# Serving an expert's overflow tokens while its weights are in place: one further block of 32 tokens worked into the expert's own body

## The chip, the cores and the metric

The kernel runs on one core of one Trainium2 chip. The metric is the device time of one execution in microseconds (us). The time before is the median of three runs; one more execution was profiled.

## The reference

A decoder block of one layer for one sequence of 256 tokens with 1024 features, all in float32. Two token mixers and a residual come first; what matters here is the routed expert network behind them:

```python
def moe_ffn(h, router_w, router_b, w_gate, b_gate, w_up, b_up, w_down, b_down):
    logits = (h @ router_w + router_b).astype(jnp.float32)
    top_v, top_i = lax.top_k(logits, EXPERT_TOP_K)          # 4 of 32
    top_w = jax.nn.softmax(top_v, axis=-1)
    comb = jnp.sum(jax.nn.one_hot(top_i, N_EXPERTS, dtype=jnp.float32) * top_w[..., None], axis=-2)
    y = jnp.zeros_like(h)
    for e in range(N_EXPERTS):
        gt = jnp.minimum(h @ w_gate[e] + b_gate[e], SWIGLU_LIMIT)
        up = jnp.clip(h @ w_up[e] + b_up[e], -SWIGLU_LIMIT, SWIGLU_LIMIT)
        hid = (up + 1) * gt * jax.nn.sigmoid(SWIGLU_ALPHA * gt)
        y = y + comb[..., e:e + 1] * (hid @ w_down[e] + b_down[e])
    return y
```

Each of the 32 experts has three matrices of 1024x1024 float32 (4.19 MB each). 256 tokens choose 4 experts each, so an expert has 32 tokens on average; how many it really has is known only when the router has run.

## The kernel before, in words

The mixers and the router take the first 350 us or so. Then come the experts, written out one after the other, in pairs p = 0 to 15 with two experts e = 2p and 2p+1.

**Tokens.** An expert serves its first 64 tokens (SLOTS) in its own body. Two one-hot matrices of 128x64 (P1, PW), which VectorE makes from the places POS and the weights COMB, gather the tokens on TensorE (`gather`, L1460, for both experts of the pair at once) and later add the result back (`combine`, L1468, 128x512 products that accumulate in four banks of PSUM).

**One expert's body** on TensorE: `project("gate")` (L1487: eight steps of two column halves, 64 tokens as the stationary operand in 64 columns of the array, 512 columns moving; L1489 the bias), with the first expert of a pair then `combine` of the pair before and two transposes (L1452); `project("up")` in two halves of 256 columns each; the transposes of the hidden values (L1497); `down` (L1504). A float32 product shows as two instructions in the trace. VectorE and ScalarE clamp, take the sigmoid and multiply between them (L1050 to L1058, L667), ScalarE copies gathered tokens and hidden values out of PSUM (L660, L673), VectorE writes the output (`gated_out`, L1016 and L1019).

**Weights.** SyncE's queue loads the 96 matrices in order into a ring of four slots, in halves of 2.1 MB (`load_half`, L380). Matrix m goes where matrix m - 4 was, so the slot of expert e's gate takes the upper matrix of expert e+1, the slot of its upper matrix takes the down matrix of e+1, and that of its down matrix the gate of e+2. `reload` waits for three things: the first half of the old matrix was used (FIRST_HALF), the further turns of that expert were done with it (FURTHER), and, for the second half, that all of it was used (DONE):

```python
                sp.wait_ge(FIRST_HALF[kind], e + 1)
                sp.wait_ge(FURTHER[kind], turns[0])
                load_half(m // 3, m % 3, m % 4, 0)
                sp.wait_ge(DONE[kind], e + 1)
                load_half(m // 3, m % 3, m % 4, 1)
```

**Further turns.** VectorE counts, ahead of the experts, for each one how many blocks of 64 tokens it has beyond the first, and lists the running sum (TAKEN, TURNS, semaphore turns_listed). Behind each expert's body, TensorE, VectorE and ScalarE each load two registers from the list and branch (`branch_if_further`) if there is a turn to do. The code of the turns stands at the end of each engine's program (`further_turns`, a loop over the turns): places less 64, one-hots (L1092, L1096), gather (L1460), ScalarE's copies (L694, L695), gate, up and down products with the same matrices, which are still held in the ring, output to lmask_t, combine. After it, a jump back.

Of the kernel before, what the change touches and what calls it, by code (L numbers as in the profile page):

```python
# [39 lines left out]
MORE = T // SLOTS - 1  # L40
MAX_TURNS = T * TOPK // SLOTS
# [65 lines left out]
def block_kernel(nc, A, out, scratch):  # L107
    ctx = ExitStack()
    with ctx:
# [24 lines left out]
        scr = sb("scr", KC * 32)[:, :].rearrange("p (k m) -> p k m", k=KC)  # L134
# [112 lines left out]
        TAKEN = QK_t[:, 1680:1776].rearrange("p (t e) -> p t e", t=MORE)  # L247
        TURNSF, TURNS = QK_t[:, 1776:1809], QK_t[:, 1812:1845].bitcast(I32)
        xeF = modrow[:, 256:768].rearrange("p (k s) -> p k s", k=KC)
        P1F, PWF = (modrow[:, o:o + 256].rearrange("p (a s) -> p a s", a=TT) for o in (768, 1024))  # L250
        PWTF, OUTF = modrow[:, 1280:1536], lmask_t[:, 0:1024]
        PWT = VM_t[:, 0:512].rearrange("p (b t) -> p b t", b=2)

# [42 lines left out]
        def branch_if_further(engine, name, e):  # L296

            engine.wait_ge(sem["turns_listed"], 1)
            first, end = turns_of(engine, e)
            branched_at[name, e] = nc.cur_bb  # L300
            engine.br_cond(end > first, f"{name}_further{e}", f"{name}_next{e}")
            nc.switch_body(f"{name}_next{e}", valid_engines=[engine.engine])

        @contextmanager
        def further_turns(engine, name, e):
# [232 lines left out]
        def _(act):  # L538
# [116 lines left out]
            for i in range(PAIRS // 2):  # L655
                for pp in range(2):
                    p = 2 * i + pp
                    for b in range(2):
                        act.wait_ge(sem["gather_full"], 2 * p + b + 1)
                        nc.scalar.activation(xe[:, pp, 4 * b:4 * b + 4].rearrange("p k s -> p (k s)"), PS[:, 1 + b, :], ACT.Copy).then_inc(sem["gather_read"], 1)  # L660
                    if p == 0:
                        act.wait_ge(sem["combT_full"], 1)
                        nc.scalar.activation(PWT[0:NE, 1, :], PS[0:NE, 3, 0:T], ACT.Copy).then_inc(sem["combT_ready"], 1)  # L663
                    for k in range(2):
                        e = 2 * p + k
                        act.wait_ge(sem["t1_ready"], e + 1)
                        nc.scalar.activation(sg, t1, ACT.Sigmoid, scale=ALPHA).then_inc(sem["sg_ready"], 1)  # L667
                        if k == 0:
                            act.wait_ge(sem["pt_full"], p + 1)
                            nc.scalar.activation(PWT[:, pp, :], PS[:, 3, 0:T], ACT.Copy).then_inc(sem["pt_read"], 1)  # L670
                        for h in range(2):
                            act.wait_ge(sem["hidT_full"], 2 * e + h + 1)
                            nc.scalar.activation(hidT[:, 2 * h:2 * h + 2, :].rearrange("p q s -> p (q s)"),  # L673
                                                 PS[:, 0, T * h:T * h + T], ACT.Copy).then_inc(sem["hidT_read"], 1)
                        branch_if_further(act, "act", e)
# [15 lines left out]
            for e in range(NE):  # L691
                with further_turns(act, "act", e) as c:
                    act.wait_ge(sem["ov_gather"], c)
                    nc.scalar.activation(PWTF, PS[:, 0, 0:T], ACT.Copy)  # L694
                    nc.scalar.activation(xeF, PS[:, 1:3, :].rearrange("p b (k t) -> p (b k) t", t=P)[:, :, 0:SLOTS], ACT.Copy).then_inc(sem["ov_copied"], 1)  # L695
                    act.wait_ge(sem["ov_t1"], c)
                    nc.scalar.activation(sg, t1, ACT.Sigmoid, scale=ALPHA).then_inc(sem["ov_sg"], 1)
                    act.wait_ge(sem["ov_hidT"], c)
                    nc.scalar.activation(hidT.rearrange("p q s -> p (q s)"), PS[:, 0, :], ACT.Copy).then_inc(sem["ov_hidTc"], 1)
# [4 lines left out]
        def _(dve):  # L704
# [317 lines left out]
            dve.sem_inc(sem["up_read"], 1)  # L1022
            gathering_of(0, 0)
# [90 lines left out]
        def _(pe):  # L1114
# [398 lines left out]
            for i in range(PAIRS // 2):  # L1513
                for pp in range(2):
# [7 lines left out]
                    for k in range(2):  # L1522
# [21 lines left out]
                        if k:  # L1544
                            pe.wait_ge(sem["up_read"], 4 * p + 3)
# [69 lines left out]
```

## Time and profile before

| | |
|---|---|
| median of three runs | 1322.08 us (1322.0 to 1324.59) |
| profiled execution | 1323.31 us, span 1321.6 us |
| TensorE products busy | 1215.0 us, 92% of the span |
| VectorE / ScalarE busy | 26% / 11% |
| granted TensorE clock, mean | 0.985 |
| moved by DMA | 467.36 MB, mean 354 GB/s |
| expert weights | 192 halves of 2.1 MB, issued on SyncE's queue |

The span is what the profile sees from the first to the last instruction. Rows of the trace carry start and length in us, the engine, the line, what is written and read, and in brackets the idle time ahead of it with what ended it. PEld is the load of the stationary operand, which runs beside the products.

### The profile page before, as it was taken

Reading aid. Unit: us, or ns where it says so; the run is one execution under the profiler, and the core shown is the slowest. Engines: PE = TensorE matmul, PEld = TensorE weight load, DVE = VectorE, ACT = ScalarE, POOL = GpSimd, SP = SyncE. Lnnn points to the kernel's source line nnn. Section 1 sums busy time; section 2 is a strip of 40 time slices with the busy share of each in tenths; the row PEclk is TensorE's granted clock in tenths of the full one; section 3 lists DMA queues with packets and bytes.
Section 4 is the critical chain, followed back from the end, with each engine's and each line's share of the span. In section 5 each row is a group of like instructions: output and inputs, shape, how many; then the busy total and the mean of one; then the engine's idle time right before and its main releaser. Section 6 shows DMA issues by size and latency. Waiting matters only on the chain.

```text
span 1321.6 us, 18765 instructions
## 1 busy us (share of the span) xinstructions
PE 1215.0 (92%) x8149; PEld 677.3 (51%) x8149; DVE 339.3 (26%) x611; ACT 145.8 (11%) x263; POOL 56.5 (4%) x122
## 2 busy tenths in 40 slices
PE   3999999999999999997989898897899999989896
PEld 2887678766545445443444434354354455434442
DVE  2263533547512211111121111121122111211112
ACT  0241311012110000010000000000000000000002
POOL 6000120120000000000000000000000000000000
PEclk9999999999999999998999999998999999999998
DMA  9934443569589999999999999993999999999994
GB/s 338 338 120 141 153 166 132 189 236 387 222 348 425 425 426 422 424 425 427 425 426 425 426 424 423 425 425 137 418 426 423 425 424 426 424 427 424 427 424 191
DMA packets 65696, 467.36 MB, mean 354 GB/s; under 512 B 4230, under 2 KB 6208, under 8 KB 32836
## 3 DMA queue, kind: packets, MB, share of 16 engines
q1 hardware_dynamic: 64324, 461.83, 85.1%
q0 software_dynamic: 1280, 4.21, 1.0%
q8 instruction: 69, 1.13, 0.4%
q14 instruction: 23, 0.19, 0.0%
HBM read 464.96 MB, written 1.06 MB: 353 GB/s over the span
## 4 chain that ended last, share of the span: by engine, by line
PE 70%; DMA 24%; DVE 2%; ACT 2%; issue 1%; SPq 0%; POOL 0%; DVEq 0%; POOLq 0%
PE PS L1487 25%; DMA ring<-in_exp_w_up 22%; PE PS L1504 13%; PE PS L1192 10%; PE PS L1460 5%; PE PS L1468 2%; PE PS L1412 2%; DMA ring<-in_w_ada 2%; PE PS L1339 1%; PE PS L1497 1%; PE PS L1137 1%; PE PS L1189 1%; PE PS L1399 1%; PE PS L1489 1%; PE PS L1328 1%
## 5 line engine op out<-in xcount | busy, mean ns | idle before, releaser
L1487 PE MATMUL PS<-ring,GAB_t 128*64 128x256 f32 (+1 forms) x3072 | 477.8, 460 | 37.6 <-DMA ring<-in_exp_w_up 31.4
L1487 PEld LDWEIGHTS PS<-ring,GAB_t 128*64 128x64 f32 x3072 | 225.6, 139 | 256.4 <-issue 143.6
L1504 PE MATMUL PS<-ring,PR_t 128*64 128x512 f32 x1056 | 241.0, 598 | 18.8 <-ACT PR_t L673 18.1
L1504 PEld LDWEIGHTS PS<-ring,PR_t 128*64 128x64 f32 x1056 | 78.6, 137 | 138.5 <-issue 130.5
L1192 PE MATMUL PS<-hT_t,ring 128*128 128x256 f32 x608 | 137.9, 383 | 0.6 <-DVE hT_t L761 0.6
L1192 PEld LDWEIGHTS PS<-hT_t,ring 128*128 128x128 f32 x608 | 113.4, 190 | 18.8 <-issue 2.5
L1056 DVE TENSOR_SCALAR PR_t<-PS 128x256 f32<-128x256 f32 x64 | 27.2, 424 | 251.9 <-PE PS L1489 251.9
L1050 DVE TENSOR_SCALAR PR_t<-PS 128x512 f32<-128x512 f32 x32 | 22.1, 691 | 253.4 <-PE PS L1489 253.4
L1016 DVE TENSOR_TENSOR PR_t<-PS,GAB_t 64x512 f32<-64x512 f32 x32 | 21.9, 683 | 208.7 <-PE PS L1504 208.7
L673 ACT ACTIVATE PR_t<-PS 128x256 f32<-128x256 f32 x64 | 24.5, 383 | 373.3 <-PE PS L1497 373.3
L1460 PEld LDWEIGHTS PS<-QK_t,hT_t 128*128 128x128 f32 x512 | 58.4, 192 | 12.7 <-issue 12.2
L1460 PE MATMUL PS<-QK_t,hT_t 128*128 128x128 f32 x512 | 61.4, 278 | 0.3 <-DVE QK_t L998 0.3
L1468 PE MATMUL PS<-PR_t,VM_t 128*128 128x512 f32 x128 | 59.2, 605 | 0.5 <-ACT VM_t L663 0.5
L667 ACT ACTIVATE WG<-PR_t 128x512 f32<-128x512 f32 x32 | 20.1, 630 | 315.1 <-DVE PR_t L1050 315.1
L523 POOL CAST selb<-eye 96x64 bf16<-96x64 f32 x32 | 6.6, 233 | 896.6 <-PE PS L1460 896.5
L1058 DVE SCALAR_TENSOR_TENSOR WG<-PR_t 128x256 f32<-128x256 f32 x64 | 39.5, 617 | 2.2
L1468 PEld LDWEIGHTS PS<-PR_t,VM_t 128*128 128x128 f32 x128 | 23.0, 189 | 33.1 <-issue 32.4
L1137 PE MATMUL PS<-ring,scr 128*32 128x256 f32 x384 | 26.4, 430 | 9.0 <-DMA ring<-in_w_ada 9.0
L1497 PEld LDWEIGHTS PS<-ident_t,WG 128*128 128x128 f32 x132 | 13.3, 140 | 40.5 <-issue 38.3
L1489 PE MATMUL PS<-PR_t,selb 96*64 96x256 bf16 (+1 forms) x198 | 32.4, 316 | 0.0
L660 ACT ACTIVATE GAB_t<-PS 128x512 f32<-128x512 f32 x32 | 19.1, 597 | 111.1 <-PE PS L1460 111.1
L1497 PE MATMUL PS<-ident_t,WG 128*128 128x128 f32 x132 | 28.6, 300 | 1.9 <-DVE WG L1106 1.9
(299 smaller groups left out, 748.3 us busy)
## 6 DMA issues: line engine op xcount, KB each, us to landing
ring<-in_exp_w_gate SPq DMA_DIRECT2D x64, 2048.0 KB, 31.2
ring<-in_exp_w_down SPq DMA_DIRECT2D x64, 2048.0 KB, 28.4
ring<-in_exp_w_up SPq DMA_DIRECT2D x64, 2048.0 KB, 30.0
ring<-in_w_ada SPq DMA_DIRECT2D x12, 2048.0 KB, 8.9
ring<-in_w_in SPq DMA_DIRECT2D x10, 2048.0 KB, 14.4
ring<-in_w_out SPq DMA_DIRECT2D x2, 2048.0 KB, 11.2
ring<-in_w_branch_b SPq DMA_DIRECT2D x1, 2048.0 KB, 14.2
ring<-in_w_branch_a SPq DMA_DIRECT2D x1, 2048.0 KB, 9.0
```

The costliest lines, as they stand in the source:

```text
L673: nc.scalar.activation(hidT[:, 2 * h:2 * h + 2, :].rearrange("p q s -> p (q s)"), PS[:, 0, T * h:T * h + T], ACT.Copy).then_inc(sem["hidT_ ...
L1056: V.tensor_scalar(u_sb[:, s], PS[:, 1 + h, 0:T], LIMIT, -LIMIT, ALU.min, ALU.max).then_inc(sem["up_read"], 1)
L1058: V.scalar_tensor_tensor(out=even_first(hid[:, s]), in0=in_twos(u_sb[:, s]), scalar=1.0, in1=in_twos(t1[:, s]), op0=ALU.add, op1=ALU.mult) ...
L1137: last = M.matmul(PS[32 * g:32 * g + 32, bank, c0:c0 + T], scr[:, k, :], w[:, k, T * (g % 2):T * (g % 2) + T], start=(k == 0), stop=(k == ...
L1192: last = M.matmul(PS[:, 4 + i % 4, 0:T], w[:, k, c0:c0 + P], x[:, k, :], start=(k == 0), stop=(k == k_all - 1))
L1412: last = M.matmul(PS[:, 4 + 2 * a + h, :], zT[:, k, P * a:P * a + P], w[:, k % 4, 512 * h:512 * h + 512], start=(k == 0), stop=(k == KC - 1))
L1460: last = M.matmul(o, h2[:, a, P * k:P * k + P], gathering[:, a, :], start=(a == 0), stop=(a == TT - 1))
L1468: last = M.matmul(PS[:, 4 + 2 * a + h, :], weighted[:, P * a:P * a + P], expert_out[:, 512 * h:512 * h + 512], start=False, stop=True, ski ...
L1487: last = M.matmul(o, x[:, s, :], quarters(chunk(slot, s))[:, js, h, :], start=(s == 0), stop=False, tile_position=(0, 64 * h))
L1489: last = M.matmul(o, selb[0:96, sel, :], bias_of[what][0:96, js, h, :], start=False, stop=True, tile_position=(0, 64 * h))
L1497: last = M.transpose(PS[:, 0, P * q:P * q + P], hid[:, P * q:P * q + P], ident)
L1504: last = M.matmul(PS[64 * h:64 * h + 64, 3, :], hidT[:, q, 64 * f:64 * f + 64], chunk(slot, 4 * (q // 2) + 2 * f + q % 2)[:, 512 * h:512 * ...
```

## The change

An expert with over 64 tokens gets code of its own for the whole of its work. The choice is made ahead of the expert instead of behind it: `branch_if_further` leads either to the plain body or to a far one that does the 64 tokens and the first further block together. A further block has 32 tokens (EXTRA) instead of 64. After each matrix has served the 64 tokens it serves these 32, with the output columns in four parts of 256 that stand in four column parts of the array (`project_extra`, `down_further`). Only what is left after that goes into the loop, with blocks of 32 too. Expert 0 has its plain body always, and all its further blocks in the loop, as the list of turns is not ready ahead of it. A plain expert now ends with a branch to the label behind it (`rejoin`). The queue's code is the same; the counts of turns are for blocks of 32.

```diff
+EXTRA = 32
+MORE = (T - SLOTS) // EXTRA
+MAX_TURNS = T * TOPK // EXTRA + 1
...
+            engine.br_cond(end > first, f"{name}_further{e}", f"{name}_plain{e}")
+            nc.switch_body(f"{name}_plain{e}", valid_engines=[engine.engine])
+
+        def rejoin(engine, name, e):
+            engine.br(f"{name}_next{e}")
+            nc.switch_body(f"{name}_next{e}", parent=branched_at[name, e], valid_engines=[engine.engine])
...
+        def further_turns(engine, name, e, with_first=None):
             nc.switch_body(f"{name}_further{e}", parent=branched_at[name, e], valid_engines=[engine.engine])
             first, end = turns_of(engine, e)
+            if with_first:
+                with_first(e, first)
+                here = nc.cur_bb
+                engine.br_cond(end > first + 1, f"{name}_rest{e}", f"{name}_next{e}")
+                nc.switch_body(f"{name}_rest{e}", parent=here, valid_engines=[engine.engine])
+                first, end = turns_of(engine, e)
+                first = first + 1
             with engine.Fori(first, end) as c:
                 yield c
             engine.br(f"{name}_next{e}")
```

On each of the three engines the order of the experts becomes:

```diff
+            expert(0)
+            for e in range(NE):
+                branch_if_further(pe, "pe", e)
+                if e:
+                    expert(e)
+                rejoin(pe, "pe", e)
```

TensorE's new helpers, and what `expert(e, c)` does beyond the plain body when c is given:

```diff
+            def project_extra(what, slot, bank, done, sel):
+                for s in range(KC + 1):
+                    for o in range(4):
+                        dst, cs = PS[32 * o:32 * o + 32, bank, 0:256], slice(256 * o, 256 * o + 256)
+                        if s < KC:
+                            M.matmul(dst, xeF[:, s, :], chunk(slot, s)[:, cs], start=(s == 0), stop=False, tile_position=(0, 32 * o))
+                        else:
+                            bias = bias3[0:96, D * (what == "up"):D * (what == "up") + D]
+                            last = M.matmul(dst, selb[0:96, sel, 0:EXTRA], bias[:, cs], start=False, stop=True, tile_position=(0, 32 * o))
+                last.then_inc(sem[done], 1)
...
+            def gather_further(turned, c):
+                pe.wait_ge(sem["ov_onehot"], c)
+                transpose_weights(PWF, turned)
+                for s in range(KC):
+                    for a in range(TT):
+                        last = M.matmul(PS[:, 1, EXTRA * s:EXTRA * s + EXTRA], h2[:, a, P * s:P * s + P], P1F[:, a, 0:EXTRA], start=(a == 0), stop=(a == TT - 1))
+                last.then_inc(sem["ov_gather"], 1)
+                pe.wait_ge(sem["ov_copied"], c)
+
+            def down_further(slot, hidden, bank):
+                for s in range(KC):
+                    for o in range(4):
+                        last = M.matmul(PS[32 * o:32 * o + 32, bank, 0:256], hidden[:, s % 2, 32 * (s // 2):32 * (s // 2) + 32],
+                                        chunk(slot, s)[:, 256 * o:256 * o + 256], start=(s == 0), stop=(s == KC - 1), tile_position=(0, 32 * o))
+                last.then_inc(sem["ov_down"], 1)
...
+                if c is not None:
+                    gather_further(2, c)
...
+                    project_extra("gate", m % 4, 3, "ov_gate", k)
                 pe.wait_ge(w_full[(m + 1) % 4][0], fill(m + 1))
                 project("up", (m + 1) % 4, x, 1, 0, T, "up_half_done", sel=k, loaded=fill(m + 1))
...
+                if c is not None:
+                    project_extra("up", (m + 1) % 4, 1, "ov_up", k)
+                    pe.wait_ge(sem["ov_t1"], c)
...
                 down((m + 2) % 4, (2, 3), "down_done")
+                if c is not None:
+                    pe.wait_ge(sem["ov_hid"], c)
+                    transpose_further(hidF, "ov_hidT")
+                    pe.wait_ge(sem["ov_hidTc"], c)
+                    down_further((m + 2) % 4, hidTF.rearrange("p (q s) -> p q s", q=2), 1)
+                    pe.wait_ge(sem["ov_out"], c)
+                    combine(PWTF, OUTF, "ov_comb")
```

VectorE makes places and one-hots for the 32 ahead of the expert's own clamps (`place_further`), does the middle of the block on 256 columns between the expert's own steps, and writes the block's output in four parts behind the expert's (`further_out`); ScalarE's copies and sigmoid for the block stand between its own in the same way:

```diff
             for t in range(MORE):
+                last = V.tensor_scalar(TAKEN[:, t, :], CNT, float(SLOTS + EXTRA * t), None, ALU.is_gt)
...
+            def further_out(bank, c):
+                dve.wait_ge(sem["ov_down"], c + 1)
+                for o in range(4):
+                    rows, cs = slice(32 * o, 32 * o + 32), slice(256 * o, 256 * o + 256)
+                    last = V.tensor_tensor(OUTF[0:32, cs], PS[rows, bank, 0:256], gate2b[rows, cs], ALU.mult)
+                last.then_inc(sem["ov_out"], 1)
...
+                if c is not None:
+                    act.wait_ge(sem["ov_gather"], c)
+                    nc.scalar.activation(PWTF, PS[:, 2, 0:T], ACT.Copy)
+                    nc.scalar.activation(modrow[:, 256:512], PS[:, 1, 0:256], ACT.Copy).then_inc(sem["ov_copied"], 1)
+                    act.wait_ge(sem["ov_t1"], c)
+                    nc.scalar.activation(sgF, t1F, ACT.Sigmoid, scale=ALPHA).then_inc(sem["ov_sg"], 1)
```

## Rows read from the trace of the kernel before

**Rows 1.** The page, bytes moved in each of 40 slices of 33 us

```profile
GB/s 338 338 120 141 153 166 132 189 236 387 222 348 425 425 426 422 424 425 427 425 426 425 426 424 423 425 425 137 418 426 423 425 424 426 424 427 424 427 424 191
```

**Rows 2.** Windows: from:to, length, busy of each engine, clock, DMA share, GB/s

```profile
1100.00:1280.00 180.00, 166.82 (x992) 79.22 (x990) 32.53 (x62) 13.49 (x28) 1.23 (x6) 0.99 1.01 425
```

**Rows 3.** Timeline of TensorE, starts of the gathers of six pairs

```profile
571.78 3.84 PE L1460 MATMUL PS<-QK_t,hT_t 128*128 128x128 f32 x32
...
871.71 3.84 PE L1460 MATMUL PS<-QK_t,hT_t 128*128 128x128 f32 x32
...
971.03 3.84 PE L1460 MATMUL PS<-QK_t,hT_t 128*128 128x128 f32 x32
...
1131.35 3.84 PE L1460 MATMUL PS<-QK_t,hT_t 128*128 128x128 f32 x32
...
1189.37 3.84 PE L1460 MATMUL PS<-QK_t,hT_t 128*128 128x128 f32 x32
```

**Rows 4.** The page's costliest groups, gate and upper products

```profile
L1487 PE MATMUL PS<-ring,GAB_t 128*64 128x256 f32 (+1 forms) x3072 | 477.8, 460 | 37.6 <-DMA ring<-in_exp_w_up 31.4
```

**Rows 5.** Timeline of TensorE, the last upper matrix

```profile
1293.86 3.35 PE L1487 MATMUL PS<-ring,GAB_t 128*64 128x256 f32 x16 [2.95 <-DMA ring<-in_exp_w_up]
```

**Rows 6.** Timeline of the further turn and the next gate

```profile
908.01 0.17 DVE L1089 TENSOR_SCALAR QK_t<-QK_t 128x2 f32<-128x2 f32 x1 [4.11 <-issue]
...
909.51 6.10 PE L1460 MATMUL PS<-modrow,hT_t 128*128 128x128 f32 x32
...
916.57 7.09 PE L1487 MATMUL PS<-ring,modrow 128*64 128x512 f32 x32 [0.96 <-ACT modrow L695]
...
944.49 3.70 PE L1468 MATMUL PS<-lmask_t,modrow 128*128 128x512 f32 x8 [1.49 <-DVE lmask_t L1019]
...
948.12 7.09 PE L1487 MATMUL PS<-ring,GAB_t 128*64 128x512 f32 x32
```

**Rows 7.** Timeline of SyncE's queue: issues of weight halves

```profile
867.23 4.92 SPq L380 DMA_DIRECT2D ring<-in_exp_w_gate  x2
923.95 0.80 SPq L380 DMA_DIRECT2D ring<-in_exp_w_up  x2
```

**Rows 8.** Windows over the further turn

```profile
893.00:903.00 10.00, 8.89 (x46) 3.25 (x46) 1.55 (x3) 0.77 (x2) 0.00 (x0) 1.00 0.86 365
903.00:908.00 5.00, 0.00 (x0) 0.00 (x0) 0.87 (x2) 0.00 (x0) 0.00 (x0) 0.96 0.13 54
908.00:923.00 15.00, 13.01 (x64) 8.61 (x66) 0.89 (x5) 0.87 (x2) 0.00 (x0) 0.79 0.00 1
923.00:928.00 5.00, 5.00 (x48) 3.15 (x46) 1.38 (x2) 0.63 (x1) 0.00 (x0) 1.00 0.63 226
```

**Rows 9.** Timeline of TensorE, expert 20 and the start of 21

```profile
985.88 3.67 PE L1487 MATMUL PS<-ring,GAB_t 128*64 128x256 f32 x32
...
993.59 3.60 PE L1504 MATMUL PS<-ring,PR_t 128*64 128x512 f32 x16
...
998.12 3.65 PE L1504 MATMUL PS<-ring,PR_t 128*64 128x512 f32 x16 [0.57 <-ACT PR_t L673]
1001.58 7.07 PE L1487 MATMUL PS<-ring,GAB_t 128*64 128x512 f32 x32
```

**Rows 10.** Forms near to the new ones: timeline, lines L1137 and L722

```profile
155.85 3.66 PE L1137 MATMUL PS<-ring,scr 128*32 128x256 f32 x64
...
347.61 1.51 PE L1436 MATMUL PS<-rw,GAB_t 128*64 128x32 f32 x32
...
L1137 PEld LDWEIGHTS PS<-ring,scr x384: 106/110/178, 15.7 to 280.8; 128*32 128x32 f32 x192
...
L722 DVE TENSOR_TENSOR modrow<-PS,modrow x4: 415/421/425, 164.1 to 281.4; 128x256 f32<-128x256 f32 x4
```

**Rows 11.** VectorE's comparisons, and a wait of SyncE's queue over 340 to 372

```profile
357.72 0.35 DVE L1037 TENSOR_SCALAR QK_t<-QK_t 128x32 f32<-128x32 f32 x3 [0.16 <-DVE QK_t L1032]
...
SPq L380 <- PE PS L1487: 0.9, 1, 0.9
```

More of the change, by code:

```diff
@@ L654, in _, with expert @@
             act.sem_inc(sem["hidT_read"], 1)
-            for i in range(PAIRS // 2):
-                for pp in range(2):
-                    p = 2 * i + pp
+            def expert(e, c=None):
+                p, k = e // 2, e % 2
+                if k == 0:
                     for b in range(2):
                         act.wait_ge(sem["gather_full"], 2 * p + b + 1)
[L660 to L675, printed above, removed]
@@ L1068, in _ @@
+            expert(0)
+            for e in range(NE):
+                branch_if_further(dve, "dve", e)
+                if e:
+                    expert(e)
+                rejoin(dve, "dve", e)
             dve.wait_ge(sem["late_loaded"], 32)
@@ L1512, in _, with expert @@
                 pe.sem_inc(sem[name], 1)
-            for i in range(PAIRS // 2):
-                for pp in range(2):
-                    p = 2 * i + pp
+            def expert(e, c=None):
+                p, k, m = e // 2, e % 2, 3 * (e % 4)
+                pp = p % 2
+                x = xe[:, pp, :, 64 * k:64 * k + 64]
+                fill = lambda j: 16 * (3 * (p // 2) + j // 4 + 1)
+                if k == 0:
                     pe.wait_ge(sem["gathering_ready"], p + 1)
@@ new lines, in expert @@
+                if e == 0:
+                    M.matmul(PS[:, 3, 320:352], ones, MSK[:, 0, :], start=True, stop=False)
+                    M.matmul(PS[:, 3, 320:352], ones, MSK[:, 1, :], start=False, stop=True).then_inc(sem["cnt_full"], 1)
+                pe.wait_ge(w_full[m % 4][0], fill(m))
+                pe.wait_ge(sem["hidT_read"], 2 * e + 1)
+                pe.wait_ge(sem["sel_ready"], e + 1)
+                project("gate", m % 4, x, 0, 0, 512, "gate_done", sel=k, loaded=fill(m), first="gate_first", gathered=2 * p if k == 0 else None)
@@ new lines, in expert @@
+                if k == 0:
+                    pe.wait_ge(sem["out_read"], 2 * p + 1)
+                    if p == 0:
+                        begin_sum(1)
+                        pe.wait_ge(sem["comb_ready"], 1)
+                        for a in range(TT):
+                            last = M.transpose(PS[0:NE, 3, P * a:P * a + P], COMB[:, a, 0:NE], ident)
+                        last.then_inc(sem["combT_full"], 1)
+                        pe.wait_ge(sem["combT_ready"], 1)
+                    combine(PWT[:, 1 - pp], OUTe, "combined")
+                    pe.wait_ge(sem["weighted_ready"], p + 1)
+                    transpose_weights(PW[:, pp], 3).then_inc(sem["pt_full"], 1)
@@ new lines, in expert @@
+                down((m + 2) % 4, (2, 3), "down_done")
+                if c is not None:
+                    pe.wait_ge(sem["ov_hid"], c)
[4 more added lines that the diff above has]
+                    combine(PWTF, OUTF, "ov_comb")
+            expert(0)
+            for e in range(NE):
+                branch_if_further(pe, "pe", e)
+                if e:
+                    expert(e)
+                rejoin(pe, "pe", e)
```

223 lines of the change are left out of this document (113 added, 110 removed).

## The prediction

> **What bounds the kernel now.** I first read the line of bytes moved in the page's slices [rows 1]. From the twelfth slice on, nearly every slice moves 422 to 427 GB/s, whatever TensorE does; one slice, the 28th, moves 137. The window [rows 2] says the same: 425 GB/s over 1100 to 1280. So in the expert stage the weight stream is a pipe that is always full, except once. Second, the hand-over from pair to pair of experts, taken from the starts of the gathers [rows 3]. While the four slots of the ring are full, a pair takes 53.4 us (three from 971.03 to 1131.35); that is TensorE's own time. From 571.78 to 871.71 five pairs take 299.9, 60.0 each. A pair's six matrices are 12 halves of 2.097 MB, and 25.17 MB at 425 GB/s is 59.2 us, 4.93 a half. So DMA sets the pace and TensorE has some 6 us of slack a pair. The page agrees: ahead of L1487 TensorE waited 37.6 us for weights [rows 4]. Third, the end: the last upper matrix is awaited (2.95 us, until 1293.86) [rows 5]; what follows to 1321.6 is a fixed tail of 27.7 us. The end is therefore when the last stream lands, plus a tail. Only time in which the stream stands still can be won.
>
> **Where it stands still.** One expert alone takes the further path: one combine from lmask_t, one move of the places [rows 6]. Run on the given inputs, the reference's router gives expert 18 77 tokens and the next 64, so this is expert 18 with one turn, and with blocks of 32 its 13 left over still need one. In the queue's rows [rows 7] the gate matrix of expert 19 is issued at 867.23 (two halves), and then nothing until 923.95: the reload of a slot waits for FURTHER, which the turn gives only after its own gate product. The windows [rows 8] show what that costs: 365, 54, 1 and 226 GB/s. Against 425 that is missing 1.4, 4.4, 15.0 and 2.3 us: 23.1 us of lost stream. By the same bytes the stream ran dry at 893 + (3650 + 270)/425 = 902.2, and started again at 928 - 2.7 = 925.3, 1.4 us after its issue. TensorE loses more: the turn ends with the next gate at 948.12 [rows 6], where expert 20, which has no turn, passes on after 30.55 us (971.03 to 1001.58) [rows 9], so 871.71 + 30.55 = 902.26. The turn costs TensorE 45.9 us, of which it regains what the full ring then allows (three pairs without a wait behind it [rows 3]).
>
> **The change, step by step.** The turn's work goes into expert 18's body, in halves of the size. I lay it over the times of an even expert [rows 9], starting at the gather at 871.71.
>
> Ahead of the upper product (+14.85, 886.6): two transposes, 0.3. The gather of 32 columns, 32 instructions: no row has this shape. The nearest is L1436, 32 moving columns with 64 columns of weights, 32 instructions in 1.5; the same gather at 128 columns takes 3.84 in a plain expert and took 6.10 in the turn [rows 3, 6, 10]. Its weights are twice as wide as L1436's, so I take just under twice the 1.5, 2.9, and keep 1.5 and 6.1 as bounds. Then TensorE waits for ScalarE's two copies; in the turn it waited 0.96 [rows 6], and the second one is now half as long, so 0.8. Then the gate product in four column parts: eight steps of four 128x256 products with 32 columns of weights. The modulation at L1137 is exactly that form, 64 instructions in 3.66, of which the last one's tail overlaps what follows [rows 10]; against 7.09 of the turn's gate [rows 6] it is half. With four short bias products 3.6. Sum 7.6: the extra gate ends at 894.2, and the queue issues 0.5 later (the turn's gate products ended at 923.66 and the issue came at 923.95, with the bias between) [rows 6, 7]: 894.7.
> Upper product 7.71, its extra part 3.6: 905.5, issue 906.0. Down 7.99 to the next work: 913.5. Two transposes and ScalarE's copy, 1.0 (in the plain body TensorE waits 0.57 for that copy, behind 0.4 of transposes [rows 9]); extra down, 64 instructions, 3.5: 918.0, issue 918.5. VectorE writes four parts of 32x256 out of PSUM; L722 takes 0.42 for 256 columns [rows 10], 1.7 in all and some 0.1 to pass on: 1.8 instead of the 1.49 waited now. Combine 3.6. Next gate at 923.4, instead of 948.12; the insertion is 21.1 us in place of 45.9. VectorE, ScalarE and their waits are hidden: the place and one-hot work (it began at 908.01 and the turn's gather at 909.51, 1.5 us [rows 6]) now stands behind the output of expert 17, which ends some 1.5 us behind the gather's start, while TensorE wants it at 886.6.
>
> **Does the stream stop?** Dry at 902.2 without new issues, each matrix adds 9.87, and an issue needs 1.4 to move data. Upper 19: 894.7 + 1.4 = 896.1 against 902.2, 6.1 spare. Down 19: 907.4 against 912.1, 4.7 spare. Gate 20: 919.9 against 921.9, 2.0 spare. Upper 20 (half of a 7.09 gate and the issue, 3.7 into the next gate: 927.1): 928.5 against 931.8, 3.3 spare. After that TensorE gains 3 us an expert. So nothing is lost, with the gate of expert 20 as the tight spot. The whole 23.1 go. TensorE itself comes 24.7 us earlier, and behind the turn it still waits for data (the pair from 1131.35 takes 58.0 instead of 53.4 [rows 3]), so the stream stays the bound to the end. The profiled 1323.31 us (span 1321.6) becomes 1300.2; the median of 1322.08 becomes 1299.0.
>
> **What is added elsewhere.** Six comparisons of counts in place of three, with a reduction over twice as much: 3 took 0.35, so some 0.5 us later for the list. The queue, once it has the list, still waits 0.9 us for the gate's first half [rows 11], which covers it; uncovered it would cost 0.5. All 31 plain experts get one more branch, to the label that follows. The branch there now makes TensorE no idle time: the gather at 871.71 and the gate at 1001.58, each behind a branch, have no idle time ahead of them [rows 3, 9]. Below 1.3 us each it is hidden in the slack. A far jump costs more: VectorE entering the turn stood idle 4.11 us [rows 6] (four register loads in it). TensorE's jump back under a busy stream, behind a 3.7 us combine, cost nothing visible (948.12). At the entry 3.65 us of down products cover its jump, so 0, at most 4.1.
> A rule would have it otherwise. The Trainium skill (Runtime: NRT & Kernel Launch, section Instruction fetch mechanics) says that a taken branch out of the current two pages of instructions stalls until the target is fetched. The far jump's 4.11 us agrees with that, and by it, at the entry too, all releases come 4.1 later, 2.1 beyond the spare: 1301.1; the new branch to the following label stays within those pages.
>
> **Rivals.** (A) As above: 1299. The chain fits row by row. 66%.
> (B) Releases come too late for the thin spare. With a bare jump of 4.1 and the gather at 6.1 all is 7.3 later; less the 2.0 spare, the stream loses 5.3: 1304.3. If in addition a TensorE that has waited is slowed as the turn's gather was (6.10 instead of 3.84 [rows 3, 6]), an extra product of 3.6 takes 2.1 more, and two of them give 1308.5. For it: in the old turn TensorE stood still and was granted 0.79 over 908 to 923 [rows 8]. Against: in the new order it never waits over 2 us. 21%.
> (C) Column parts don't overlap their weight loads. One median load is 0.110 us [rows 10]; 64 bare ones would add 7.0 to each matrix, 21.1 in all, less 2.0: 19.1 of the 23.1 stay, 1318. Against: at L1137 64 loads and 64 products together took 3.66. 2%. The Trainium skill (TensorE: Matmul & The Clock Gate, section The mechanism) says a weight load runs beside products only if the row group differs, which column parts don't offer; the trace disagrees, with 3.66 us for both.
> (D) Slower: the additional branch makes TensorE stand still at every expert. Without waits for data (37.6 [rows 4]) and with 24.7 less for the turn, TensorE alone would end at 1321.6 - 62.3 = 1259.3. With 31 branches of b each it becomes the bound from b = 1.3, and is slower than now from b = 2.0. At 3.3 (the 4.11 less some 0.8 of queued work): 1259.3 + 102 = 1361.6. For it: control flow has cost 4.11 once. Against: the present branch shows no gap, and the new target is the next instruction. 8%.
> (E) Nothing changes: the count of turns is what it was, and if the release of the slot still came only after 923, the stream would be as empty. Nothing in the order supports it. 3%.
>
> **Numbers.** A difference under 0.2%, 2.6 us, is about what this measurement can't tell from none. The likeliest is A, 1299. The range starts at 1297 (a slightly slower rate in my sum of missing bytes, and the spread of runs) and reaches into B, to 1308, leaving out B's far end, C, D and E. Faster: A, B and most of C, 0.89. Same 0.03. Slower, D's part over 2.0: 0.08.
>
> **What the new profile should show.** No slice below 400 GB/s behind the start; the issues of upper 19, down 19 and gate 20 near 895, 906 and 918; products with 32 columns of weights from modrow in 3.6 us a matrix; next gate near 923; waits for DMA back four pairs later; the last upper matrix awaited until about 1271. Wrong would make me: stretches with under 400 GB/s at 902 to 922 (B), a gap ahead of every expert (D), products of 10 us (C).

## The result, and the profile after

The changed kernel takes 1310.6 us (median of 4 runs, 1308.95 to 1311.09) against 1323.34 for the kernel before in the same comparison (4 runs): a ratio of 0.9901 with a 95% interval of 0.9884 to 0.9918. It is faster by 12.7 us, where the prediction had 23.1 and a range that ended at 1308. The profiled execution took 1310.66 (span 1308.9).

The page of the kernel after, the line of bytes in 40 slices of 33 us (it answers to [rows 1]), the lines of the costliest groups with the waits for weights (to [rows 4]), and the gathers, where the "idle before" is new:

```profile
GB/s 338 341 127 140 151 172 130 195 214 389 233 332 424 426 425 425 424 424 425 425 427 424 425 426 427 423 421 337 363 428 418 423 425 427 425 426 426 425 424 203
...
L1549 PE MATMUL PS<-ring,GAB_t 128*64 128x256 f32 (+1 forms) x3072 | 478.6, 461 | 35.2 <-DMA ring<-in_exp_w_up 31.5
...
L1522 PEld LDWEIGHTS PS<-QK_t,hT_t 128*128 128x128 f32 x512 | 61.7, 200 | 18.9 <-issue 18.4
L1522 PE MATMUL PS<-QK_t,hT_t 128*128 128x128 f32 x512 | 65.1, 288 | 6.2 <-issue 5.9
```

The one slice of 137 GB/s is gone, but two slices of 337 and 363 stand in its place. Half of the hole in the weight stream is filled, not all of it. And the gathers have 5.9 us of idle time put down to "issue", time in which TensorE waited for nothing that the profile shows.

The timeline of TensorE through expert 18's body and on to the next gate product, kernel after (it answers to [rows 6] and, laid over an even expert, to [rows 9]; columns: start, length, idle time before in brackets):

```profile
866.93 3.65 PE L1601 MATMUL PS<-ring,PR_t 128*64 128x512 f32 x16 [0.57 <-ACT PR_t L693]
875.98 4.18 PE L1522 MATMUL PS<-QK_t,hT_t 128*128 128x128 f32 x18 [5.39 <-issue]
880.66 3.36 PE L1522 MATMUL PS<-QK_t,hT_t 128*128 128x128 f32 x14 [0.50 <-issue]
883.95 7.79 PE L1549 MATMUL PS<-ring,GAB_t 128*64 128x512 f32 x32
...
895.86 3.96 PE L1580 MATMUL PS<-modrow,hT_t 128*128 128x32 f32 x32
900.57 6.26 PE L1563 MATMUL PS<-ring,modrow 128*32 128x256 f32 x64 [0.75 <-ACT modrow L688]
...
914.67 3.66 PE L1563 MATMUL PS<-ring,modrow 128*32 128x256 f32 x64
...
927.46 3.66 PE L1588 MATMUL PS<-ring,maskU_t 128*32 128x256 f32 x64 [0.47 <-ACT maskU_t L697]
932.95 3.70 PE L1530 MATMUL PS<-lmask_t,modrow 128*128 128x512 f32 x8 [1.83 <-DVE lmask_t L1099]
936.58 3.65 PE L1549 MATMUL PS<-ring,GAB_t 128*64 128x512 f32 x16
```

Everything is there in the planned order. Three things are longer than planned: 5.39 us of standing ahead of the first gather, the gather and gate product behind it, and the first product over the 32 further tokens (6.26 us, where the next two take 3.66). The windows over the same stretch (length, busy time of PE, PEld, DVE, ACT and POOL, granted clock, DMA share, GB/s; they answer to [rows 8]) and the issues of the queue (to [rows 7]):

```profile
876.00:880.00 4.00, 4.00 (x18) 3.87 (x18) 0.76 (x5) 0.23 (x1) 0.20 (x2) 0.50 0.97 401
880.00:884.00 4.00, 3.50 (x17) 3.11 (x16) 0.00 (x0) 0.37 (x1) 0.22 (x2) 0.50 0.99 414
...
900.00:903.00 3.00, 2.43 (x24) 1.18 (x28) 0.00 (x0) 0.52 (x2) 0.00 (x0) 0.50 0.58 246
903.00:906.00 3.00, 3.00 (x32) 1.38 (x28) 0.00 (x0) 0.00 (x0) 0.00 (x0) 0.52 0.09 33
906.00:910.00 4.00, 4.00 (x50) 2.47 (x44) 0.42 (x1) 0.42 (x1) 0.00 (x0) 1.00 0.56 176
```

```profile
866.04 4.92 SPq L395 DMA_DIRECT2D ring<-in_exp_w_gate  x2
907.03 0.80 SPq L395 DMA_DIRECT2D ring<-in_exp_w_up  x2
918.52 1.38 SPq L395 DMA_DIRECT2D ring<-in_exp_w_down  x2
931.22 0.81 SPq L395 DMA_DIRECT2D ring<-in_exp_w_gate  x2
```

The granted clock is 0.50, the lower of its two levels (1.2 GHz), in both slow stretches. The releases come at 907.03, 918.52 and 931.22. The profiled execution before had its last issue at 867.23 [rows 7], this one 1.19 us earlier, so the plan's 894.7, 906.0 and 918.5 are 893.5, 904.8 and 917.3 here: the releases are 13.5, 13.7 and 13.9 us late. Put into the prediction's own account of the stream (dry at 901.0 by the same shift, 9.87 us of work a matrix, 1.4 us from issue to data), that is 908.4 against 901.0, 7.4 lost; then 919.9 against 918.3, 1.6; then 932.6 against 929.8, 2.8: 11.8 us in all. The missing bytes of the windows between 896 and 935 give 11.5. So about half of the 23.1 us was still lost, and nearly the whole miss lies in those 13.5 us of delay on TensorE between 870.5 and 907.

One thing needs care in what follows. The part ahead of the experts ends up to 2 us earlier or later from one execution to the next (the first gather starts between 351.97 and 354.24 in the ten profiles). For small differences I therefore also compare the stretch from the start of the first gather to the end of the wait for the last upper matrix, from each profile's timeline: 940.73 before (353.13 to 1293.86), 930.39 after (351.97 to 1282.36).

### The profile page after: what moved, and what is told of

It reads as the page before. It is cut to its first block, busy times and chain, and to the rows that moved or that the text cites. A ratio compares the mean times of both kernels' runs of the same rounds, so it can differ in the third digit from the quotient of the medians.

```text
span 1308.9 us, 18881 instructions
## 1 busy us (share of the span) xinstructions
PE 1206.5 (92%) x8213; PEld 676.9 (52%) x8213; DVE 339.0 (26%) x615; ACT 145.3 (11%) x263; POOL 57.4 (4%) x122
## 4 chain that ended last, share of the span: by engine, by line
PE 70%; DMA 24%; DVE 2%; ACT 1%; issue 1%; SPq 0%; POOL 0%; DVEq 0%; POOLq 0%
PE PS L1549 25%; DMA ring<-in_exp_w_up 20%; PE PS L1601 12%; PE PS L1254 10%; PE PS L1522 5%; PE PS L1530 3%; DMA ring<-in_exp_w_down 2%; PE PS L1474 2%; DMA ring<-in_w_ada 2%; PE PS L1401 1%; PE PS L1594 1%; PE PS L1199 1%; PE PS L1251 1%; PE PS L1461 1%; PE PS L1551 1%
## 5 line engine op out<-in xcount | busy, mean ns | idle before, releaser
L1601 PE MATMUL PS<-ring,PR_t 128*64 128x512 f32 x1024 | 232.3, 594 | 19.0 <-ACT PR_t L693 17.5
L1601 PEld LDWEIGHTS PS<-ring,PR_t 128*64 128x64 f32 x1024 | 75.8, 136 | 133.6 <-issue 127.2
L1522 PEld LDWEIGHTS PS<-QK_t,hT_t 128*128 128x128 f32 x512 | 61.7, 200 | 18.9 <-issue 18.4
L1522 PE MATMUL PS<-QK_t,hT_t 128*128 128x128 f32 x512 | 65.1, 288 | 6.2 <-issue 5.9
L1199 PE MATMUL PS<-ring,scr 128*32 128x256 f32 x384 | 25.7, 419 | 7.9 <-DMA ring<-in_w_ada 7.9
L1110 DVE TENSOR_TENSOR PR_t<-PR_t,WG 128x512 f32<-128x512 f32 x32 | 22.2, 693 | 25.4 <-ACT WG L681 25.4
## 6 DMA issues: line engine op xcount, KB each, us to landing
ring<-in_w_out SPq DMA_DIRECT2D x2, 2048.0 KB, 11.6
ring<-in_w_branch_b SPq DMA_DIRECT2D x1, 2048.0 KB, 13.7
```

The lines of the kernel that those rows point to most:

```text
L1199: last = M.matmul(PS[32 * g:32 * g + 32, bank, c0:c0 + T], scr[:, k, :], w[:, k, T * (g % 2):T * (g % 2) + T], start=(k == 0), stop=(k == ...
L1522: last = M.matmul(o, h2[:, a, P * k:P * k + P], gathering[:, a, :], start=(a == 0), stop=(a == TT - 1))
L1601: last = M.matmul(PS[64 * h:64 * h + 64, 3, :], hidT[:, q, 64 * f:64 * f + 64], chunk(slot, 4 * (q // 2) + 2 * f + q % 2)[:, 512 * h:512 * ...
```

## The experiments

Two theories stood against each other. The **jump theory**: the jump into far code costs all three engines 4 to 7 us, TensorE's isn't hidden behind the work it has in hand, and the clock falls because it stood still; with the target next to the branch the prediction's 1299 or so should come. The **clock theory**: the new order's own gaps and sparse gather (32 moving columns) slow TensorE, wherever the code lies. And a question about the change: does the time come from serving the 32 tokens while the matrix is in place, or from the block being half as large?

**near18.** The two bodies of expert 18 change places on all three engines: the one with the further block stands right behind its branch, the plain one far away.

```diff
+                if e == NEAR:                      # NEAR = 18, on each engine
+                    near_first(pe, "pe", e, expert)
+                    continue
                 branch_if_further(pe, "pe", e)
...
+            engine.br_cond(end > first, f"{name}_further{e}", f"{name}_plain{e}")
+            nc.switch_body(f"{name}_further{e}", parent=branched_at[name, e], valid_engines=[engine.engine])
+            first, end = turns_of(engine, e)
+            with_first(e, first)
```

> The changed kernel, with one thing moved: on all three engines the body of expert 18 with its 32 further tokens stands right behind its branch, and its plain body far away (never run here). Instructions, register loads and waits are the same. Theory 1, the far jump: TensorE's 5.4 us without work ahead of expert 18's gather go, with the 0.5 in its middle and the half clock behind it; all releases come 9.7 us earlier, the stream stands still some 1 to 3 us instead of 11.6, and the time is 1300 to 1303 us. Theory 2, the merged body is too long for the stream however it is entered (the extra gate product at half clock, 6.3 instead of 3.6 us, and four register loads ahead of the body): the gap of 5.4 us stays for the greater part, and the time stays within 2 us of 1310.6.

Measured: 1303.6 us (1300.98 to 1304.18), a ratio of 0.9849 [0.9832, 0.9865] to the kernel before, inside the range of the prediction, and 0.6 above the 1300 to 1303 that the jump theory expected. Its timeline of TensorE, from the end of expert 17 on:

```profile
868.67 3.65 PE L1635 MATMUL PS<-ring,PR_t 128*64 128x512 f32 x16 [0.57 <-ACT PR_t L721]
872.26 3.84 PE L1556 MATMUL PS<-QK_t,hT_t 128*128 128x128 f32 x32
...
887.24 3.66 PE L1614 MATMUL PS<-modrow,hT_t 128*128 128x32 f32 x32
891.64 5.35 PE L1597 MATMUL PS<-ring,modrow 128*32 128x256 f32 x64 [0.75 <-ACT modrow L716]
```

The gather follows the down product without a gap and runs at 3.84 us. So the standing belongs to where the code lies. The first extra product still takes 5.35 instead of 3.66, so one piece of the clock theory holds too. Releases came at 897.18, 908.68 and 921.38; by the plan shifted to this execution (its last issue ahead of them was at 867.78) they are 1.9, 2.1 and 2.3 us late. Only the last was too late for the stream, which moved 334 GB/s over 920 to 925, 1.1 us lost, and with the windows beside it 1.3. The prediction's spare of 2.0 would have left 0.3 of loss, so that spare was some 1 us too generous.

**only_pe_far.** near18 with TensorE's body alone put back into the far place, VectorE's and ScalarE's near.

```diff
-            if e == NEAR:
+            if e == NEAR and name != "pe":
                 plain_away(engine, name, e, with_first)
```

> As near18, but on TensorE the body of expert 18 with its further tokens is far away again; on VectorE and ScalarE it is near. If TensorE's own jump is what delays the releases, this is as slow as the changed kernel: 5 us of idle time ahead of expert 18, 1308 to 1311 us. If VectorE's or ScalarE's jump mattered, it lies between, below 1307.

Measured: 1309.09 us (1307.0 to 1309.86), ratio 0.9889 [0.9871, 0.9907]. The timeline of TensorE:

```profile
877.52 4.18 PE L1556 MATMUL PS<-QK_t,hT_t 128*128 128x128 f32 x18 [6.61 <-issue]
```

TensorE's jump alone brings nearly the whole loss back: 6.61 us of standing, and the releases at 905.59, 917.10 and 929.80. VectorE's jump, which stood 6.63 us in the changed kernel (its next instruction at L1084 began at 878.67), was never on the path, as even the plan wants its one-hot columns only some 6 us later (they were done at 879.5, the plan's transposes begin at 885.4).

**late_branch.** TensorE branches behind its gather, gate and combine products, ScalarE behind its first copies, so that the jump has other work in hand; VectorE as in the change.

```diff
+            def head(e):         # gather, gate product, combine
...
+            def tail(e, c=None): # further gather and all behind it
...
             for e in range(NE):
+                if e:
+                    head(e)
                 branch_if_further(pe, "pe", e)
                 if e:
-                    expert(e)
+                    tail(e)
                 rejoin(pe, "pe", e)
```

> The changed kernel, with the branch moved on TensorE behind the gather, the gate product and the combine of an expert, and on ScalarE behind the copies of the gathered tokens; the bodies for further tokens stay far away. Theory 1, the far jump: it is now covered by some 8 us of queued products, TensorE shows no idle time at it, and the time is 1299 to 1302 us. Theory 2, the body is too long anyway: 1308 to 1311 us. If the extra gate product still runs at half clock without any idle time ahead of the expert (6.3 us instead of 3.6), that clock comes from the small gather ahead of it and not from the jump.

Measured: 1306.04 us (1305.57 to 1309.74), ratio 0.9871 [0.9854, 0.9887]. Between near18 and the change. The timeline of TensorE:

```profile
887.15 0.38 PE L1521 MATMUL PS<-ident_t,QK_t 128*128 128x128 f32 x2
890.23 0.43 PE L1521 MATMUL PS<-ident_t,modrow 128*128 128x128 f32 x2 [2.70 <-issue]
890.50 5.53 PE L1587 MATMUL PS<-modrow,hT_t 128*128 128x32 f32 x32
896.78 6.31 PE L1570 MATMUL PS<-ring,modrow 128*32 128x256 f32 x64 [0.75 <-ACT modrow L692]
```

The visible part of the jump is shorter, 2.70 us, but it stands right ahead of the sparse gather, which goes on at 5.53 and leaves the extra product at 6.31. VectorE's columns for this block were done at 881.9, so TensorE didn't wait for them. The release came at 903.30. Both expectations missed: the time lies between 1302 and 1308, and TensorE did stand still. With more products ahead of the branch less of the jump shows, but 3.7 us of combine didn't hide it. The profiled execution is the slowest of the four (1309.74); from first gather to last upper matrix it took 924.26 us, 6.1 less than the change.

**away10.** The other side of the question: the plain body of expert 10 on TensorE is put far away, where the stream has spare. Nothing else changes.

```diff
+                if e == 10:
+                    branch_if_further(pe, "pe", e)
+                    pe.br("pe_away10")
+                    nc.switch_body("pe_next10", parent=branched_at["pe", e], valid_engines=[pe.engine])
+                    continue
...
+            nc.switch_body("pe_away10", parent=branched_at["pe", 10], valid_engines=[pe.engine])
+            expert(10)
+            pe.br("pe_next10")
```

> The changed kernel, with TensorE's plain body of expert 10, which has no further tokens, put far away: one more jump there and back, where the weight stream has its full queue of about 25 us. Theory 1: TensorE stands still for 4 to 6 us at the start of expert 10 and its gather is slow behind it, as at expert 18, but no slot is released late enough for the stream to run dry, so the time stays at 1310.6 within 2 us. Theory 3, that a far jump is costly wherever it stands: some 6 to 10 us more.

Measured: 1313.5 us (1311.57 to 1314.42), ratio 0.9928 [0.9911, 0.9945], 2.9 above the change. The timeline of TensorE at expert 10:

```profile
629.70 3.65 PE L1601 MATMUL PS<-ring,PR_t 128*64 128x512 f32 x16 [0.56 <-ACT PR_t L693]
637.79 5.42 PE L1522 MATMUL PS<-QK_t,hT_t 128*128 128x128 f32 x32 [4.44 <-issue]
643.14 7.09 PE L1549 MATMUL PS<-ring,GAB_t 128*64 128x512 f32 x32
```

A jump of 4.44 us and a slowed gather, 6.1 us together, and the stream stayed at 425 GB/s. From first gather to last upper matrix it took 930.53 us against 930.39 after. The medians are 2.9 us apart where at most 2 was expected. The two profiled executions differ by 1.9, of which 0.55 lies ahead of the first gather and 1.2 behind the last wait; that is a reading of two profiles, not a separate test.

The two stretches are equal only in sum, as the jumps at expert 18 cost something else here than in the changed kernel. Timeline of TensorE at the next gate, the queue's issues, and windows:

```profile
876.62 5.44 PE L1522 MATMUL PS<-QK_t,hT_t 128*128 128x128 f32 x32 [5.33 <-issue]
...
936.34 9.65 PE L1549 MATMUL PS<-ring,GAB_t 128*64 128x512 f32 x32 [3.81 <-issue]
```

```profile
902.91 0.80 SPq L395 DMA_DIRECT2D ring<-in_exp_w_up  x2
...
942.59 3.98 SPq L395 DMA_DIRECT2D ring<-in_exp_w_up  x2
```

```profile
935.00:940.00 5.00, 3.66 (x10) 1.34 (x12) 0.00 (x0) 0.00 (x0) 0.00 (x0) 0.50 0.66 282
940.00:945.00 5.00, 5.00 (x23) 1.63 (x22) 0.00 (x0) 0.00 (x0) 0.00 (x0) 0.85 0.34 102
```

The way in was cheaper: 5.33 us and no second stop, the gate product 7.0 us late and the first release at 902.91. But the jump back, which shows no idle time in the changed kernel, stood 3.81 us here, with the gate product behind it at 9.65, and the upper matrix of expert 20 was issued at 942.59, too late for the stream. Against 425 GB/s the windows miss 6.6 us over 896 to 935 and 5.5 over 935 to 945, 12.1 in all, where the changed kernel misses 11.5. So what was lost is lost at expert 18, and nothing is left for the jump at expert 10. The same program text at another place in TensorE's program had another price, both ways; why wasn't tested.

**behind32.** Blocks of 32 in four column parts, but done behind the expert's own work, as before the change.

```diff
             for e in range(NE):
-                branch_if_further(pe, "pe", e)
                 if e:
                     expert(e)
+                branch_if_further(pe, "pe", e)
                 rejoin(pe, "pe", e)
...
-                with further_turns(pe, "pe", e, expert if e else None) as c:
+                with further_turns(pe, "pe", e) as c:
```

> One part of the change alone: further blocks have 32 tokens in four column parts, but all of them stand behind the expert's body, as in the kernel before. Every theory: the slot of expert 18's gate is released some 2.5 us earlier than before with the extra gate at half clock (5 us at full clock), so 1318 to 1321 us. If it comes near 1311, the smaller block explains the whole gain and merging brings nothing.

Measured: 1323.29 us (1321.52 to 1324.8, 10 runs), ratio 1.0005 [0.9996, 1.0015]. No gain at all, where I had expected 1318 to 1321. Its timeline of TensorE and its queue:

```profile
909.77 6.88 PE L1580 MATMUL PS<-modrow,hT_t 128*128 128x32 f32 x32
917.39 6.03 PE L1563 MATMUL PS<-ring,modrow 128*32 128x256 f32 x64 [0.75 <-ACT modrow L724]
...
938.30 4.08 PE L1549 MATMUL PS<-ring,GAB_t 128*64 128x512 f32 x18
```

```profile
923.62 0.81 SPq L395 DMA_DIRECT2D ring<-in_exp_w_up  x2
```

TensorE is back at the next gate 9.8 us earlier than before (938.30 for 948.12), and the program's end doesn't move: the slot of the gate matrix is released at 923.62, where it was 923.95. The half-size gather and product ran slowed, 6.88 and 6.03, and gave up what their size had saved ahead of the release. What the change wins, it wins by doing the work while the matrix is in place. A merged body with a block of 64 was not run, so how much of the block's size is needed for that stays open.

Three more runs, on near18, take apart the first extra product that is too long.

**wide_gather.** The gather computes 64 moving columns, of which ScalarE's copy (not in the lines below) takes 32; the products that follow are unchanged. **combine_between.** The combine of the pair stands between the gather and the wait for ScalarE, so that TensorE doesn't wait. **wide_between.** Both.

```diff
-                        last = M.matmul(PS[:, 1, EXTRA * s:EXTRA * s + EXTRA], h2[:, a, P * s:P * s + P], P1F[:, a, 0:EXTRA], start=(a == 0), stop=(a == TT - 1))
+                        last = M.matmul(PS[:, 1, SLOTS * s:SLOTS * s + SLOTS], h2[:, a, P * s:P * s + P], P1F[:, a, 0:SLOTS], start=(a == 0), stop=(a == TT - 1))
                 last.then_inc(sem["ov_gather"], 1)
+                if between:          # the pair's combine
+                    between()
                 pe.wait_ge(sem["ov_copied"], c)
```

> As near18, with the gather of the further tokens over 64 moving columns instead of 32 (the second 32 are zeros and aren't used), since 32 and 128 columns took the same 3.7 to 3.8 us there. Theory 1, the sparse gather ahead of it makes the half clock of the extra gate product: that product now takes 3.6 us instead of 5.35, releases come 1.7 us earlier and the stream's last loss of about 1.3 us goes: 1 us faster than near18. Theory 2, the half clock comes from the 0.75 us of waiting for ScalarE: nothing changes, 5.3 us again.

> As near18, with the combine of the pair before moved between the further tokens' gather and the wait for ScalarE's copies. Theory 1, the sparse gather makes the half clock: the combine falls into it instead (up to 7 us instead of 3.7), the wait of 0.75 is covered, and the sum is unchanged within 1 us. Theory 2, the wait makes it: no half clock anywhere, the extra gate product 3.6 us, 2.5 us of TensorE's time saved and 1 us less in all.

> Both edits, the wide gather and the combine between, on near18. If the releases still are the bound there, 1 to 2 us below near18; the stream then never stands still and the last upper matrix is awaited 917 to 919 us after the first gather, where it was 919.95 in near18 and 940.73 in the kernel before.

Measured: wide_gather 1302.84 us (1299.21 to 1304.44), ratio 0.984 [0.9817, 0.9863]; combine_between 1303.49 (1302.13 to 1304.45), 0.9848 [0.9831, 0.9865]; wide_between 1303.27 (1299.72 to 1304.11), 0.984 [0.982, 0.9861]. None differs from near18 by more than this measurement can tell, but their timelines of TensorE do, first wide_gather's, then combine_between's, then wide_between's:

```profile
886.80 3.68 PE L1614 MATMUL PS<-modrow,hT_t 128*128 128x64 f32 x32
891.23 5.32 PE L1597 MATMUL PS<-ring,modrow 128*32 128x256 f32 x64 [0.75 <-ACT modrow L716]
```

```profile
887.60 5.38 PE L1564 MATMUL PS<-PR_t,VM_t 128*128 128x512 f32 x8
892.90 3.66 PE L1597 MATMUL PS<-ring,modrow 128*32 128x256 f32 x64
```

```profile
883.76 3.68 PE L1614 MATMUL PS<-modrow,hT_t 128*128 128x64 f32 x32
887.28 3.65 PE L1564 MATMUL PS<-PR_t,VM_t 128*128 128x512 f32 x8
890.86 3.66 PE L1597 MATMUL PS<-ring,modrow 128*32 128x256 f32 x64
```

With 64 columns and a wait, the product behind is slowed (5.32). With 32 columns and no wait, what stands behind is slowed too, now the combine (5.38 instead of 3.65). Only with 64 columns and no wait is nothing slowed. The granted clock goes with it: 0.57 over 891 to 895 in wide_gather, 0.66 over 888 to 893 in combine_between, 1.00 over 884 to 895 in wide_between. So the sparse gather, and the wait behind a gather of 64 columns, each come with about 1.7 us more; one profile of each run shows it. wide_between then issues at 894.72, 906.22 and 918.92, where the plan, shifted to this execution (last issue at 867.79), has 895.3, 906.6 and 919.1, and its stream is whole.

It isn't faster than near18 for that, where 1 to 2 us were expected, its last upper matrix was awaited 920.03 us after the first gather instead of 917 to 919, and it is 3 to 4 us above the prediction. Where do these stand? The windows at the end of the stream, before, then near18, then wide_between (the last column is GB/s):

```profile
1295.00:1300.00 5.00, 5.00 (x39) 2.88 (x38) 1.04 (x2) 0.00 (x0) 0.00 (x0) 0.83 0.95 397
...
1300.00:1310.00 10.00, 8.86 (x46) 3.22 (x45) 2.39 (x7) 2.25 (x4) 0.00 (x0) 1.00 0.14 57
```

```profile
1275.00:1280.00 5.00, 5.00 (x38) 3.01 (x34) 1.03 (x2) 0.00 (x0) 0.00 (x0) 0.76 0.81 338
1280.00:1285.00 5.00, 5.00 (x30) 1.91 (x28) 1.85 (x6) 0.38 (x1) 0.00 (x0) 1.00 0.21 85
```

```profile
1275.00:1280.00 5.00, 5.00 (x38) 3.08 (x34) 1.04 (x2) 0.00 (x0) 0.00 (x0) 0.74 0.61 257
1280.00:1285.00 5.00, 5.00 (x32) 1.92 (x28) 1.86 (x6) 0.38 (x1) 0.00 (x0) 1.00 0.18 77
```

Turned into full-rate time at 425 GB/s, the stream ends at 1301.0 before, 1280.0 in near18 and 1278.9 in wide_between. From each one's first gather (353.13, 353.88, 353.91) that is 947.9, 926.1 and 925.0: 21.8 and 22.9 us earlier, against 23.1 less 1.3 = 21.8 and 23.1 less some 0.2. The account of the stream holds to a few tenths. But the end doesn't follow the last byte. It follows the last half of the upper matrix, which was awaited until 7.1 us ahead of the stream's end before, 6.2 in near18 and 5.0 in wide_between (1293.86, 1273.83, 1273.94). Counted to that wait, near18 won 20.8 us and wide_between 20.7. So near18's 23.1 divide into 20.8 won, 1.3 of lost stream and 1.0 of this; wide_between's into 20.7, 0.2 and 2.2. The profiled 1303.52 of near18 is 19.8 below the 1323.31 of before, as its first gather began 0.75 later (353.88) and its tail is 0.2 longer; with wide_between's 1304.11 these are 0.8 and 0.7. Why the stream goes on for a shorter time behind that wait in these two kernels I haven't tested; it stays open. When the last down matrix was issued doesn't order the three: 22.8, 25.7 and 22.9 us ahead of the end of that wait (1271.03, 1248.11 and 1251.01).

## Why the prediction was wrong, by its own steps

- **What bounds the kernel** was right. The weight stream is full except for one hole, and the runs' times follow what is lost in it: behind32 frees nothing in the stream and wins nothing although TensorE is 9.8 us ahead; away10 stands 4.44 us on TensorE with the stream full and loses no bytes there. The end of the sum, that the time ends when the last stream lands plus a fixed tail, was 1.0 us off in near18 and 2.2 in wide_between: it goes by the last upper matrix.
- **What the change removes** was right in size: with the jump away, the stream's end comes 21.8 to 22.9 us earlier.
- **"At the entry 3.65 us of down products cover its jump, so 0"** is the step that failed. TensorE stood 5.39 us behind those very products and another 0.50 into the new code, and the gather and gate product ran at the lower clock: the gate product began at 883.95. By near18 the gather starts 3.59 us behind the start of the last down product and the gate 3.77 behind that, which from 866.93 makes 874.29. That is 9.7 us in place of 0, and 5.6 more than the 4.1 that I had as the most. The same way in was 9.8 us late at the gate in only_pe_far and 7.0 in away10. The analogy was with the jump back at 948.12, under the same kind of cover; it didn't hold for the way in, and not always for the way back (3.81 us in away10). Of the 13.5 us by which the first release was late, 11.6 go with the far place of the bodies, as near18 is only 1.9 late; with TensorE's alone far (only_pe_far) it is 11.7 late by the same plan, so 9.8 of them are TensorE's jump and what is slow behind it.
- **The consequence of standing** was missed with it. The full jump costs more than its idle time, as what follows is slow until the clock is back: 4.3 of the 9.7 us are that and the second stop.
- **The gather of 32 columns** was put at 2.9, between 1.5 and 6.1. It takes 3.66 at the full clock (near18), 3.96 in the changed kernel. Scaling down from the 1.51 us row with 64 columns of weights was wrong: with 128 columns of weights it takes what 64 and 128 moving columns take (3.68 and 3.84). **The wait for the copies** was right (0.8, measured 0.75).
- **"Extra product 3.6"** was right for two of three, 3.66 each, and mis-sized for the first: 6.26 in the changed kernel and 5.35 in near18. I had priced a slowed product only as part of rival B.
- The four output parts (1.71 us) and the combine (3.70) took what was foretold, and the choice at the 30 other experts costs nothing that can be seen: pairs with a full ring follow each other in 53.44 us as before (gathers at 959.49, 1012.93, 1066.37 and 1119.81).
- **The rivals.** B was the right one in kind: releases too late for the thin spare, by the jump and by slowed products. Its worst case was 11.5 us late and 1308.5; what came was 13.5 late and 1310.6. Its "against", that TensorE never waits over 2 us in the new order, was the same mistake as above. A's 66% should have been B's. C is out (64 loads and 64 products in 3.66), D is out, and so is E. C's price was also too high: its 64 loads of 0.110 us run beside one another, and all loads of the same stretch keep the load side busy for 1.92 us, not 7.0 (window 927.50 to 931.10 of the changed kernel).

The Trainium skill (Runtime: NRT & Kernel Launch, section Instruction fetch mechanics) says that a taken branch out of the current two pages of instructions stalls until the target's page is fetched. The changed kernel (5.39), away10 (4.44) and only_pe_far (6.61) agree, and near18, with no idle time, shows the other side; the rows show the standing and not the fetch. The jump back stood 3.81 us in away10 and not visibly in the changed kernel. The prediction weighed this rule, at 4.1 us and 1301.1, gave it no chance of its own, and set it aside.

## What to carry to other kernels

When rare work is given a body of its own, the place of the body is part of its cost: a far one cost this kernel 5.5 us (only_pe_far to near18) to 7.0 us (the change to near18), and TensorE still stood 5.39 us behind 3.65 us of products in hand. Its price isn't fixed: the same way in made the gate 7.0 to 9.8 us late in three kernels. Only the nearest and the farthest place were tried, none between. Lay the body that will be taken next to the branch, or branch where the resource that sets the end has spare. near18, at 1303.6 us, beats both kernels that way; it is laid out for the expert that these inputs overload, so as it stands it shows a price and is no general answer. And count release times, not work: half the work behind the matrix won nothing (behind32), the same work beside it, with its body as far away, won 12.7 us (the change), and with its body near 19.3 (near18). Half the work behind the matrix with its body near was not run.

## What was not expected of the hardware

- The jump of an engine into far code made TensorE stand 4.44 and 5.33 us in one run (away10), 5.39 in another and 6.61 in a third, and VectorE 4.11 with the stream nearly empty [rows 6] and 6.63, 6.93 and 7.05 with it full (the change, late_branch, away10). With the body next to the branch VectorE still stood 1.14 (near18). A jump back was invisible in the changed kernel and took 3.81 in away10. Both can stop a second time further in: TensorE for 0.50, VectorE for 3.09.
- The granted clock was 0.50 over 876 to 884, behind the 5.39 us of standing. It also fell to 0.67 over 890 to 895 in near18, with no more than 0.75 us of waiting, behind a gather of 32 instructions with few moving columns.
- A gather with 128x128 weights takes 3.66, 3.68 and 3.84 us for 32, 64 and 128 moving columns: fewer columns save 0.2 us at most. The loads of the weights take about as long by themselves: the page has 61.7 us of them for 16 gathers, 3.86 each, beside 65.1 of products.
